# The order of the first FFN pass by feature chunks, late transposes in pairs of chunks, and one reduction moved to VectorE

## The edit

It has four parts. In the first pass the gate block of feature chunk 1 is multiplied beside the tiles of chunk 0, one chunk of x later, with the rounding and the load of its weights moved forward; the two sums of squares stand together before the last chunk of x, and only the up block of chunk 1 is left behind them. The warm-up before it has 9 steps in place of 11. The turns before the second FFN and before the embedding gate go in four sets of two chunks in place of two sets of four, over PSUM banks 2, 3, 1, 2, and two weight roundings of ScalarE are put ahead of the first of these turns. In the last norm the squares of the third column part are summed by VectorE and no longer by ScalarE.

```diff
+FIRST_OP = {(GATE, 0, 0): 0, (UP, 0, 0): 1, (GATE, 1, 0): 2, (GATE, 0, 1): 3, (UP, 0, 1): 4, (GATE, 1, 1): 5, (UP, 1, 0): 6, (UP, 1, 1): 7}
+FIRST_UNIT = {n: (2 * c + m, part) for (m, c, part), n in FIRST_OP.items()}
...
-WARM_UP = 11
+WARM_UP = 9
...
-    FIRST_BANKS = {(0, 1): (0, 1), (0, 0): (2, 3), (1, 1): (4, 5), (1, 0): (6, 7)}
+    FIRST_BANKS = {(0, 1): (0, 1), (0, 0): (2, 3), (1, 1): (4, 6), (1, 0): (5, 7)}
...
     def turn_bank(i):
-        return 2 + i % 2
+        return 2 + i % 2 if i < 2 else (2, 3, 1, 2)[(i - 2) % 4]
 
     def chunks_of(i):
-        lo = 4 * (1 - i) if i < 2 else 4 * (i % 2)
-        return lo, lo + 4
+
+        if i < 2:
+            return 4 * (1 - i), 4 * (1 - i) + 4
+        return 2 * ((i - 2) % 4), 2 * ((i - 2) % 4) + 2
...
-        hi_set(2)
-        hi_set(3)
         round_to(U_OUT + KC + SLOTS - 2, U_OUT + KC + SLOTS)
+        for i in range(2, 6):
+            hi_set(i)
+        round_to(U_OUT + KC + SLOTS, U_OUT + KC + SLOTS + 1)
...
-        hi_set(4)
-        hi_set(5)
+        for i in range(6, 10):
+            hi_set(i)
         round_to(U_GATE + SLOTS - 2, U_END)
...
-            tok_square(PLE_NORM, u_tok[:, c:c + w], c, w, x, (gated, x + 1))
+            else:
+                tok_square(PLE_NORM, u_tok[:, c:c + w], c, w, x, (gated, x + 1))
...
             dve.wait_ge(gated, x + 1)
+            if x == len(GATE_PARTS) - 1:
+
+                dve.scalar_tensor_tensor(squares_out[:, cols], u_tok[:, cols], 1.0, u_tok[:, cols], ALU.mult, ALU.mult,
+                                         accum_out=tok_stat[:, 0, PLE_NORM + x:PLE_NORM + x + 1]).then_inc(tok_squared, 1)
+                dve.wait_ge(tok_joined, 3)
+                join_squares(PLE_NORM, 5 + len(GATE_PARTS), x)
             dve.tensor_tensor(t_tok[:, cols], u_tok[:, cols], late_gains[:, 1, cols], ALU.mult).then_inc(tok_scaled, 1)
-            if x > 1:
-                join_squares(PLE_NORM, 5 + x, x - 1)
-        dve.wait_ge(tok_joined, 3)
-        join_squares(PLE_NORM, 5 + len(GATE_PARTS), len(GATE_PARTS) - 1)
+            if x == 1:
+                join_squares(PLE_NORM, 5 + x + 1, x)
         residual(tok_reciprocal(PLE_NORM), 6 + len(GATE_PARTS))
...
         def turn_set(i, src, ready):
             pe_.wait_ge(*ready)
-            if i >= 2:
-
-                pe_.wait_ge(t_lo_ready, i - 1)
+            before = [w for w in range(i) if turn_bank(w) == turn_bank(i)]
+            if before:
+                pe_.wait_ge(t_lo_ready, before[-1] + 1)
...
-                        if t == 0 and k % 4 == 0:
-                            pe_.wait_ge(t_lo_ready, 2 + k // 4 + 1)
+                        if t == 0 and k % 2 == 0:
+                            pe_.wait_ge(t_lo_ready, 2 + k // 2 + 1)
...
+            sp_load(sp, unit_loaded(2))
             load_xt(3)
...
+                if c in (1, 4):
+                    act_op(act, 0, FIRST_OP[GATE, 1, c // 4])
                 for k in (1, 0):
                     act_square(act, k, c - 1, x_first, x_in)
-            for n in range(4, 6):
-                act_op(act, 0, n)
...
             act_silu(act, 0, 2)
+            act_silu(act, 0, 3)
...
             for k in range(KC):
+                if k == KC - 1:
+                    for n in (1, 0):
+                        pe_sum_up(pe_, n)
                 for h in (1, 0):
-                    pe_first(pe_, 0, h, k)
-            for k in range(KC):
-                pe_first(pe_, 1, 1, k)
-                if k in (3, 4):
-                    pe_sum_up(pe_, 4 - k)
-                if k in (5, 6):
-                    pe_row(pe_, 6 - k)
+                    for m in (GATE, UP):
+                        pe_first(pe_, m, 0, h, k)
+                if k == KC - 1:
+                    for n in (1, 0):
+                        pe_row(pe_, n)
+                for kk in ([k - 1] if 0 < k < KC - 1 else [k - 1, k] if k > 0 else []):
+                    for h in (1, 0):
+                        pe_first(pe_, GATE, 1, h, kk)
             pe_.wait_ge(rb_kept, 2)
-            for k in range(KC):
-                pe_first(pe_, 1, 0, k)
+            for h in (1, 0):
+                for k in range(KC):
+                    pe_first(pe_, UP, 1, h, k)
```

More of the change, by code:

```diff
@@ L478, in sp_raw_free @@
         elif t == 0:
-            sp.wait_ge(lo_ready, rounds_of(2 * (i // 2) * 2 + i % 2 + 2))
+            sp.wait_ge(lo_ready, rounds_of(FIRST_OP[i % 2, i // 2, 1]))
         elif i // 2 == 0:
@@ L520, in op_source @@
         if t == 0 and n < 8:
-            c, part, i = n // 4, n % 4 // 2, n % 2
-            u = 2 * c + i
+            u, part = FIRST_UNIT[n]
             return chunked(raw(u)[:, part * HALF:(part + 1) * HALF]), u, None
@@ L568, in piece_slot @@
         cols = [slice(0, 2 * P), slice(2 * P, 4 * P), slice(0, 4 * P)][i // 2]
-        hi, lo = op_slot(0, i % 2 + (2 if i >= 4 else 0))
+        hi, lo = op_slot(0, FIRST_OP[i % 2, 0, i // 4])
         return hi[:, cols], lo[:, cols]
@@ L576, in dve_piece @@
     def dve_piece(dve, i):
-        dve.wait_ge(hi_ready, i + 1)
+        dve.wait_ge(hi_ready, i + 1 if i < 4 else rounds_of(FIRST_OP[i % 2, 0, 1]))
         hi, lo = piece_slot(i)
@@ L811, in chain_nth, with pe_first @@
         return 2 * (t - 1) + m + 1
-    def pe_first(pe_, c, h, k):
-        banks = FIRST_BANKS[c, h]
-        part = 2 * (k // PAIRED)
+    def pe_first(pe_, m, c, h, k):
+        n = FIRST_OP[m, c, k // PAIRED]
         i, j = first_place(h, k)
-        if c == 0:
+        if c == 0 and m == GATE:
             pe_.wait_ge(ulo_ready, 2 * k + 2 - h)
[L821 to L830, removed]
+        if h == 1:
+            pe_.wait_ge(lo_ready, m + 1 if c == 0 and k < 2 else rounds_of(n))
+        w = [x[:, k % PAIRED * P:(k % PAIRED + 1) * P] for x in op_slot(0, n)]
+        for s, (a, b) in enumerate(passes(w, [x_hi(i, j), x_lo(i, j)])):
+            mm = pe_.matmul(PS[:, FIRST_BANKS[c, h][m], :], a, b, start=(k == 0 and s == 0), stop=(k == KC - 1 and s == 2))
+        if h == 0 and k % PAIRED == PAIRED - 1:
+            mm.then_inc(product_done, 1)
+        if h == 1 and k == KC - 1:
+            mm.then_inc(first_done, 1)
     def pe_product(pe_, t, m, i):
@@ L927, in dve_first_block @@
         c, h = H_ORDER[0][x]
-        dve.wait_ge(*((first_done, 2 * c + m + 1) if h == 1 else (product_done, 4 * c + 2 + m + 1)))
+        dve.wait_ge(*((first_done, 2 * c + m + 1) if h == 1 else (product_done, FIRST_OP[m, c, 1] + 1)))
         dve_finish(dve, 0, m, x, PS[:, FIRST_BANKS[c, h][m], :])
@@ L1263, in hi_set @@
             act.wait_ge(turned, i + 1)
-            act.activation(t_hi[:, c0:c1, :], PS[:, turn_bank(i), :].rearrange("p (c n) -> p c n", c=4), ACT.Copy).then_inc(t_hi_ready, 1)
+            act.activation(t_hi[:, c0:c1, :], PS[:, turn_bank(i), 0:(c1 - c0) * P].rearrange("p (c n) -> p c n", n=P), ACT.Copy).then_inc(t_hi_ready, 1)
         def tok_square(r, src, c, n, at, ready):
@@ L1375, in act_late @@
                 act.activation(tok_stat[:, 1, PLE_NORM + 1:PLE_NORM + 2], eps[:, 0:1], ACT.Sqrt)
-            act_round(act, u, used(u - SLOTS + 1))
+            if u > U_OUT + KC + SLOTS:
+                act_round(act, u, used(u - SLOTS + 1))
         bank_squares(FFN2_NORM, 2, used(U_GATE))
         tok_sqrt(FFN2_NORM, (tok_joined, 2), doubled=True)
-        hi_set(4)
-        hi_set(5)
+        for i in range(6, 10):
+            hi_set(i)
         round_to(U_GATE + SLOTS - 2, U_END)
@@ L1403, in lo_set @@
             dve.wait_ge(t_hi_ready, i + 1)
-            dve.tensor_tensor(t_lo[:, c0:c1, :], PS[:, turn_bank(i), :].rearrange("p (c n) -> p c n", c=4),
+            dve.tensor_tensor(t_lo[:, c0:c1, :], PS[:, turn_bank(i), 0:(c1 - c0) * P].rearrange("p (c n) -> p c n", n=P),
                               t_hi[:, c0:c1, :].bitcast(F32), ALU.subtract).then_inc(t_lo_ready, 1)
@@ L1554, in dve_late @@
             gained(t_tok, early_gains[:, 1, :], b, 2)
-        lo_set(2)
-        lo_set(3)
+        for i in range(2, 6):
+            lo_set(i)
         residual(scale, 4)
@@ L1584, in dve_late @@
         residual(tok_reciprocal(FFN2_NORM), 6)
-        lo_set(4)
-        lo_set(5)
+        for i in range(6, 10):
+            lo_set(i)
         for u in range(U_GATE + SLOTS - 2, U_END):
@@ L1772, in pe_late @@
             pe_.matmul(PS[:, 0, 0:P], ident[:, :], ident[:, :], start=True, stop=True)
-        turn_set(2, u_tok, (u_tok_ready, 1))
-        turn_set(3, u_tok, (u_tok_ready, 2))
+        for i in range(2, 6):
+            turn_set(i, u_tok, (u_tok_ready, i // 2))
         def turn_h2(t):
@@ L1813, in pe_late @@
             pe_.matmul(PS[:, 1, 0:P], ident[:, :], ident[:, :], start=True, stop=True)
-        turn_set(4, h_tok, (tok_h, 3))
-        turn_set(5, h_tok, (tok_h, 4))
+        for i in range(6, 10):
+            turn_set(i, h_tok, (tok_h, i // 2))
         def gate_part(x, k):
@@ L1826, in pe_late @@
             pe_.wait_ge(lo_ready, rounded(U_GATE + k))
-            pe_.wait_ge(t_lo_ready, 5)
```

(18 more changed lines are left out.)

## The computation

```python
D_MODEL, SEQ, D_FF, PLE_DIM = 1024, 1024, 2816, 256

def _rmsnorm(x, g):
    y = x * lax.rsqrt(jnp.mean(x * x, axis=-1, keepdims=True) + EPS)
    return y * g

def _swiglu(u, wg, wu, wd):
    return (jax.nn.silu(u @ wg) * (u @ wu)) @ wd

def reference(x, p, ...):
    h = x
    f = _swiglu(_rmsnorm(h, ffn1_pre_g), ffn1_w_gate, ffn1_w_up, ffn1_w_down)
    h = h + 0.5 * _rmsnorm(f, ffn1_post_g)
    proj = _rmsnorm(h, mix_pre_g) @ w_in
    ...                                   # sparse attention o_nsa and gated linear attention o_gla
    mix = jnp.concatenate([o_nsa, o_gla], axis=-1) @ w_out
    h = h + _rmsnorm(mix, mix_post_g)
    f = _swiglu(_rmsnorm(h, ffn2_pre_g), ffn2_w_gate, ffn2_w_up, ffn2_w_down)
    h = h + 0.5 * _rmsnorm(f, ffn2_post_g)
    e = p @ ple_proj
    gate = jax.nn.sigmoid(h @ ple_gate)
    return h + _rmsnorm(e * gate, ple_post_g)
```

## Baseline

| what | value |
|---|---|
| time, median of 3 runs | 1054.15 us (1053.54 to 1064.37) |
| profiled execution: its own time / span of the slowest core | 1056.86 us / 1055.1 us |
| spans of cores 0 to 7 | 1055.1, 1053.3, 1054.6, 1046.8, 1050.5, 1052.0, 1051.0, 1048.2 us |
| TensorE busy | 1033.2 us (98%), 4918 matmuls |
| VectorE / ScalarE busy | 734.9 us (70%) / 426.1 us (40%) |
| chain that ended last | PE 87%, DVE 5%, DMA 4%, ACT 2% |
| memory read | 106.79 MB, 102 GB/s over the span |

### Profiler output for the unedited kernel

One profiled execution on the slowest core, in us unless ns is written; L12 is line 12 of the kernel. 1 busy time (PEld: TensorE's weight loads), 2 busy tenths in 40 slices (PEclk: granted clock), 3 DMA queues, 4 the chain that ended last, 5 costly groups with the idle time before them and its releaser, 6 DMA issues.

```text
span 1055.1 us, 13026 instructions; the slowest of 8 cores (1046.8 to 1055.1 us)
## 1 busy us (share of the span) xinstructions
PE 1033.2 (98%) x4918; PEld 850.6 (81%) x4918; DVE 734.9 (70%) x1119; ACT 426.1 (40%) x682; POOL 5.2 (0%) x21
## 2 busy tenths in 40 slices
PE   7999999999999999999999999999989999999996
PEld 6878888888888888888888888887888775978885
DVE  5797766757586666757576666899733545699996
ACT  6663323131322323131322323453322354578885
POOL 1000000000000000000000000000000000000000
PEclk9999999999999999999999999999999999999999
DMA  8112112111111112112111112601463215599991
GB/s 257 45 40 61 60 44 77 41 54 47 60 61 40 61 40 80 41 41 60 60 52 49 61 41 80 219 1 36 140 206 106 60 49 176 177 313 333 328 342 63
DMA packets 32637, 108.15 MB, mean 102 GB/s; under 512 B 3720, under 2 KB 4544, under 8 KB 32320
## 3 DMA queue, kind: packets, MB, share of 16 engines
q1 hardware_dynamic: 32336, 107.24, 31.7%
q0 software_dynamic: 96, 0.05, 0.0%
q10 hardware_dynamic: 144, 0.05, 0.0%
HBM read 106.79 MB, written 0.52 MB: 102 GB/s over the span
## 4 chain that ended last, share of the span: by engine, by line
PE 87%; DVE 5%; DMA 4%; ACT 2%; issue 1%; SPq 0%; DVEq 0%; ACTq 0%
PE PS L856 36%; PE PS L878 22%; PE PS L2354 7%; PE PS L1678 6%; PE PS L826 3%; PE PS L2325 2%; PE PS L2303 2%; DMA w_more<-in_weights 2%; PE PS L2381 1%; PE PS L1659 1%; PE PS L1623 1%; PE PS L1822 1%; DMA x_first<-in_xt 1%; DVE wb L513 1%; DMA w<-in_cmp_w 1%
## 5 line engine op out<-in xcount | busy, mean ns | idle before, releaser
L856 PE MATMUL PS<-x_op,r_hi 128*128 128x512 f32 x1120 | 344.8, 389 | 0.0
L856 PEld LDWEIGHTS PS<-x_op,r_hi 128*128 128x128 f32 x1120 | 210.3, 188 | 43.6
L856 PE MATMUL PS<-x_op,r_lo 128*128 128x512 f32 x560 | 217.8, 389 | 0.0
L878 PE MATMUL PS<-h_hi,r_hi 128*128 128x512 f32 x352 | 137.7, 391 | 0.8 <-ACT fT L966 0.5
L878 PE MATMUL PS<-h_lo,r_hi 128*128 128x512 f32 x352 | 137.0, 389 | 0.0
L878 PE MATMUL PS<-h_hi,r_lo 128*128 128x512 f32 x352 | 137.0, 389 | 0.0
L984 DVE TENSOR_TENSOR fT<-fT,PS 128x512 f32<-128x512 f32 x160 | 105.9, 683 | 36.3 <-PE PS L878 36.3
L856 PEld LDWEIGHTS PS<-x_op,r_lo 128*128 128x128 f32 x560 | 105.1, 188 | 21.8
L554 ACT ACTIVATE r_hi<-w_raw 128x512 fp32r<-128x512 f32 x108 | 66.6, 621 | 101.6 <-PE PS L878 87.5
L554 ACT ACTIVATE r_hi<-s_raw 128x512 fp32r<-128x512 f32 x80 | 49.2, 626 | 91.3 <-PE PS L878 33.5
L878 PEld LDWEIGHTS PS<-h_hi,r_hi 128*128 128x128 f32 x352 | 66.1, 188 | 15.6 <-ACT fT L966 0.9
(11 more groups left out here) (333 smaller groups left out, 1590.3 us busy)
## 6 DMA issues: line engine op xcount, KB each, us to landing
w_raw<-in_weights SPq DMA_DIRECT2D x112, 512.0 KB, 3.6
w_more<-in_weights SPq DMA_DIRECT2D x60, 512.0 KB, 11.7
xT<-in_xt SPq DMA_DIRECT2D x2, 2048.0 KB, 13.2
w<-in_cmp_w SPq DMA_DIRECT2D x16, 256.0 KB, 3.9
x_first<-in_xt SPq DMA_DIRECT2D x7, 512.0 KB, 11.8
early_gains<-in_early_gains SPq DMA_DIRECT2D x1, 1536.0 KB, 14.8
late_gains<-in_late_gains SPq DMA_DIRECT2D x1, 1024.0 KB, 10.9
w_raw<-in_weights SPq DMA_DIRECT2D x4, 128.0 KB, 6.6
```

Source lines behind the costliest of these rows:

```text
L856: mm = pe_.matmul(PS[:, bank, :], a, b, start=(OPENS[i] and j == 0 and s == 0), stop=(j == PAIRED - 1 and s == 2), skip_group_check=True)
L878: mm = pe_.matmul(PS[:, ring[r % 4], :], a, b, start=(c == 0 and s == 0), stop=(c == 1 and s == 2))
```

## Expected

TensorE was taken to bound the kernel, busy 1033.2 of 1055.1 us. The terms 0.8 + 0.2 + 0.6 + 0.7 = 2.3 us took 1054.15 to about 1051.9 us, 8 times in 10 between 1048.8 and 1055.0.

## Timing with the edit

Faster: a run takes 0.61% less time than it did.

The changed kernel takes 1049.9 us, the kernel before 1054.54 us, each the median of 13 executions taken side by side. The ratio is 0.9939 with a 95% interval of 0.9912 to 0.9967, so 6.4 us less (3.5 to 9.3 us); my forecast was 2.3 us less. The plain medians differ by 4.6 us.

A forecast was written before the change was run, and what follows sets the result against it.

The forecast's parts named there:

- the end of the first pass: Two TensorE waits at the first pass's end, 0.3 us for h's low part and 0.5 us for a PSUM copy, go: 0.8 us.
- the turn before the second FFN: Pairs of chunks shrink the 1.1 us wait for the split by about half; 0.2 us of 0.5 us counted.
- the turn before the gate: At the turn before the embedding gate, transposes, high part and low part halve, with no load behind: 0.6 us goes.
- the tail: The last square moves from ScalarE to VectorE and runs under the 1.28 us table load: about 0.7 us.
- the opening: First pass's start: the 3.6 us wait for the first chunks of x precedes any second-chunk tile and stays; no gain counted.
- The two warm-up steps: Before the first pass, two warm-up steps less only lengthen the wait for x; no gain counted.
- My argument for the end of the pass: At the first pass's end, one gate block less is left to scale and put through Silu, so both waits (0.8 us) go.
- The feared loss at the opening: Second gate unit's earlier load and splits starve TensorE among first chunks, clock stays low longer: 4 us lost, 1056 us.
- My reason for the loss: Turn before the second FFN: weight loads run unbroken most of that stage, ending just in time, so 0.2 of 0.5 us.

## Review

### Why the prediction was wrong

I forecast 2.3 us less, as the sum of 0.8 us at the end of the first pass, 0.2 us at the turn before the second FFN, 0.6 us at the turn before the gate and 0.7 us in the tail. The measured ratio is 0.9939 (0.9912 to 0.9967), 6.4 us less. The direction and the small size were right, and 1049.9 us lies inside my range of 1048.8 to 1055.0 us; the gain was under-forecast by more than half. Split by the two halves of the change, I had 0.8 us for the first pass, and its middle core gained 2.15 us from that part alone; I had 1.5 us for the late stages, and the middle core gained 1.80 us. The steps that failed are the price of the waits at the first pass's end, the opening that I put at nothing, and TensorE's clock behind the last turn, which I left out.

**The main cause.** It is the first pass, where TensorE no longer waits at three places: for x near 21 us (0.5 us idle), for the low part of h at the pass's end (0.3 us) and for a PSUM copy behind it (0.5 us). With the first-pass part alone the kernel took 1051.3 us, 3.5 us less than before, and its middle core gained 2.15 us; with the late part alone it took 1053.68 us, a middle core 1.80 us faster. The two add up to the 3.90 us that the middle core gained from the whole change. With the second gate block of the pass taken from beside the first again, and the sums of squares and norm rows back in their places, the middle core lost 1.7 us of its gain and the slowest 3.2 us.

**The end of the first pass: the mechanism right, the size off.** I priced it by the idle times in the list of waits, 0.3 us for the low part of h and 0.5 us for a PSUM copy. The step that failed is that an idle time is not what a wait costs. The timeline of TensorE in the kernel before (core 3) shows the starts:

```profile
56.64 0.39 PE L826 MATMUL PS<-x_op,r_lo 128*128 128x512 f32 x1
57.32 0.50 PE L878 MATMUL PS<-h_hi,r_hi 128*128 128x512 f32 x1 [0.29 <-DVE h_lo L913]
57.66 0.40 PE L878 MATMUL PS<-h_lo,r_hi 128*128 128x512 f32 x1
57.89 0.39 PE L878 MATMUL PS<-h_hi,r_lo 128*128 128x512 f32 x1
...
64.04 0.39 PE L878 MATMUL PS<-h_hi,r_lo 128*128 128x512 f32 x1
64.93 0.50 PE L878 MATMUL PS<-h_hi,r_hi 128*128 128x512 f32 x1 [0.51 <-ACT fT L966]
65.27 0.40 PE L878 MATMUL PS<-h_lo,r_hi 128*128 128x512 f32 x1
```

A matmul lasts 0.39 us, but in an unbroken row one starts every 0.23 us. A wait breaks that overlap: from 56.64 to 57.32 us are 0.68 us, 0.45 us over the usual 0.23 us where the idle time says 0.29 us, and the next start comes 0.34 us later, 0.11 us over. The second wait costs 0.89 - 0.23 = 0.66 us and again 0.11 us. Together 0.45 + 0.11 + 0.66 + 0.11 = 1.33 us stood where I counted 0.8 us. The Trainium skill, "TensorE: Matmul & The Clock Gate", in "Step-by-step: what each phase is for", says that the drain of one matmul overlaps the fill of the next, so that a lone matmul is longer than the spacing in a stream; the trace agrees, with 0.39 us (0.50 us behind a wait) against a spacing of 0.23 us. Measured over all cores, the stage of the down projection went from 22.71 to 21.76 us, 0.95 us by itself, and the wait for the low part ahead of it (0.45 us) is gone too.

**The opening: put at nothing, and that failed.** I said that the wait for the first chunks of x stands before any tile of the second feature chunk and so stays. It does stay: the slowest core of the profiled execution waits 3.2 us there, and its clock is granted at 0.86 from 12 to 24 us, as on the slowest core before. But I looked at that one core alone. On 13 of the 16 cores that ran the old order, TensorE caught up with VectorE's splits of x once more at 20.1 to 22.7 us, a wait of about 0.5 us, and with the second gate beside the first none of 32 cores does. In the kernel before (core 3):

```profile
19.50 0.39 PE L826 MATMUL PS<-x_op,r_lo 128*128 128x512 f32 x1
20.41 0.73 PE L826 MATMUL PS<-x_op,r_hi 128*128 128x512 f32 x2 [0.52 <-DVE x_op L741]
```

From start to start these are 0.91 us in place of 0.23 us, and 0.11 us more follow at the next start, so such a wait costs 0.8 us, or, on 13 of 16 cores, 0.6 us on the mean core. On the mean core of the traces the down projection starts 1.58 us earlier (58.70 to 57.12 us), of which the wait for h is 0.45 us; that leaves 1.1 us for the opening, 0.5 us of it without a place. But those means are uncertain by 0.4 us, and the profiled execution of the kernel before was a long one (1056.86 us against a median of 1054.54 us). The timed executions leave less: of the 2.15 us that the first-pass part gave the middle core, 1.40 us lie at the pass's end and 0.75 us in the opening, little more than the wait near 21 us. The two warm-up steps that I put at nothing are worth nothing that shows: with them back the middle core was at -0.25 us (-0.5 to 0.65).

The change also does what I had not seen: the two sums of squares and the two norm rows now stand together, so that VectorE finishes the low part of h 1.6 us earlier than with the rows 2.3 us apart. With the interleave and the rows put back, and all else changed, that wait was 0.9 us, three times that of the kernel before, and the middle core had only 0.4 us over a kernel with the late part alone. My argument for the end of the pass, one block less to scale there, held for the PSUM copy (the down projection kept 0.8 us of its gain) and failed for the low part of h.

**The feared loss at the opening did not come.** My strongest way to a slower kernel was that the load and splits of the second gate unit starve TensorE. They do delay ScalarE's work on the third chunk of x, which begins at 13.8 us on the mean core with the old order and at 14.8 us with the new. But TensorE has the second gate's products to run meanwhile: between 14.6 and 17.5 us it waits on 5 of 32 cores, by 0.3 to 1.2 us, where it waited for that chunk on 7 of 16 cores before, by up to 2.6 us.

**The two turns: right in their fixed part.** The turn before the second FFN went from 2.10 to 1.57 us, and that stage grew from 97.57 to 97.74 us, so 0.35 us stayed of 0.53; I had counted 0.2 of 0.5 us. My reason for the loss, weight loads that end just in time, does not show: TensorE's waits near 1020 us, late in that stage, come to 0.3 us on the mean core with the old turn and with the new. What came back is a wait of 0.6 us for rounded weights 4 us behind the turn, in place of one of 0.5 us that stood 9 us behind it. The turn before the gate lost 0.52 us and the gate products at full clock took 11.6 in place of 11.5 us, so 0.4 us stayed where I had 0.6 us.

**TensorE's clock behind the gate's turn: missing from the sum.** Three of the 8 cores of the kernel before took 13.0 us for the gate products, the others 11.5 us: their granted clock fell to 0.50, which is 1.2 GHz in place of 2.4 GHz, after TensorE had stood idle twice for about 0.84 us around the eight transposes. With the turn in four sets of two chunks no core of 32 showed it, and with only this turn put back two of 8 did, 13.0 us each; in all 7 of 24 cores with the old turn. That is 1.5 us on 7 of 24 cores, or 0.44 us on the mean core. The Trainium skill, "TensorE: Matmul & The Clock Gate", in "What's actually happening", says that a clock gate follows how busy the engine has been recently; the runs agree that less idle time around the turn keeps the clock up. What the gate asks for exactly, these runs don't tell.

**The tail: right.** The time behind TensorE's last product went from 7.08 to 6.31 us, 0.77 us where I had 0.7 us: the square now runs on VectorE under ScalarE's table load of 1.28 us.

**The slowest of eight.** The parts above make about 4 us on the middle core, and the ratio says 6.4 us (3.5 to 9.3). The slowest core gained 5.0 us (3.8 to 5.8) over more executions. Whether the distance from the middle to the slowest core really shrank is not settled: it changed by -1.0 us, with an interval from -2.05 to 0.1 us. Chance weighs on a slowest core that the change does not touch: stretches at a granted clock of 0.50 between 769 and 787 us stand on 7 of the 56 profiled cores, two of them in the kernel before and one in the changed one. I had reasoned for one core and not for the slowest of eight.

### What to carry to other kernels

Price a wait of a pipelined engine by the distance of the starts around it, not by its idle time, and look for it on every core: a small wait on 13 of 16 cores does not show on the one whose opening went worse. When a stage is fed by other engines at nearly the rate at which it consumes, give it work of its own beside each fed piece, and ask what else in its order that moves earlier. After a short idle stretch of TensorE look at the granted clock of the products behind it on all cores.

### What the runs showed of the hardware

I had not expected the clock to fall after so little: two idle times of about 0.84 us around eight transposes were followed by a granted clock of 0.50 on 7 of 24 cores, and by 13.0 in place of 11.5 us for the 72 products of the gate; with idle times of 0.85 and 0.36 us no core of 32 did it. At the opening an idle time of 4.2 us (core 1 of the kernel before) brought a granted clock of 0.72 over the stretch from 12 to 24 us, and one of 1.89 us a granted clock of 0.57 from 10 to 14 us (core 0 of the kernel with the first-pass part alone), while another of 1.89 us left it at 1.00 (core 6 of the kernel with the gate's turn put back). So how long TensorE was idle does not settle it alone; the same program meets it on some cores and not on others.
